# Attention of a decoder trunk on eight cores: split fp32r products replaced by plain fp32, softmax in halves of four heads, and a new order of scores, turning and output projection

**Profiler page.** The page is one execution under the profiler, slowest core; times in us unless marked ns, Lnnn a source line. Parts: engine busy times, 40 slices in busy tenths (PEclk is TensorE's granted clock), DMA queues, the critical chain, the costliest instruction groups (busy, mean ns, idle before and its releaser), DMA issues. The chain is left out here.

```text
span 498.2 us, 7888 instructions; the slowest of 8 cores (495.1 to 498.2 us)
## 1 busy us (share of the span) xinstructions
PE 462.9 (93%) x2796; PEld 393.5 (79%) x2796; DVE 393.9 (79%) x639; ACT 319.9 (64%) x555; POOL 200.8 (40%) x215
## 2 busy tenths in 40 slices
PE   2999999799999999999999999999559899999995
PEld 1899999799999999999999999976256455545552
DVE  3776668577567899999999966688786887888993
ACT  4555567576445688777877644548544787777861
POOL 6534400353232124656555631233100147777770
PEclk9999999899999999999999999999757999999998
DMA  7999997545398888676666685776024699999990
GB/s 193 277 316 307 205 267 232 153 129 170 103 322 251 251 271 250 223 218 213 212 214 209 187 278 187 236 260 187 17 84 133 206 321 330 328 342 311 330 315 26
DMA packets 35467, 112.89 MB, mean 227 GB/s; under 512 B 3609, under 2 KB 9161, under 8 KB 35427
## 3 DMA queue, kind: packets, MB, share of 16 engines
q1 hardware_dynamic: 33072, 110.30, 69.6%
q10 hardware_dynamic: 2227, 2.03, 2.4%
q0 software_dynamic: 128, 0.05, 0.1%
HBM read 110.92 MB, written 1.45 MB: 226 GB/s over the span
## 5 line engine op out<-in xcount | busy, mean ns | idle before, releaser
L828 DVE TENSOR_TENSOR w_l<-raw_a,w_h 128x1024 fp32r<-128x1024 f32 x129 | 158.7, 1247 | 28.3 <-ACT w_h L575 27.5
L1233 PE MATMUL ps<-hn_s,w_h 128*128 128x392 f32 x480 | 143.9, 369 | 0.4
L575 ACT ACTIVATE w_h<-raw_a 128x1024 fp32r<-128x1024 f32 x129 | 132.7, 1048 | 16.9 <-DMA raw_a<-stream 11.8
L1234 PE MATMUL ps<-hn_s,w_l 128*128 128x196 f32 x480 | 121.8, 254 | 0.0
L1234 PEld LDWEIGHTS ps<-hn_s,w_l 128*128 128x128 f32 x480 | 92.5, 193 | 0.0
L1233 PEld LDWEIGHTS ps<-hn_s,w_h 128*128 128x128 f32 x480 | 90.9, 189 | 1.7 <-issue 1.4
L1233 PE MATMUL ps<-act_s,w_h 128*128 128x392 f32 x304 | 89.2, 365 | 1.0 <-DVE w_l L828 0.6
L828 DVE TENSOR_TENSOR w_l<-raw_b,w_h 128x1024 fp32r<-128x1024 f32 x60 | 73.1, 1242 | 13.7 <-ACT w_h L575 13.7
L1234 PE MATMUL ps<-act_s,w_l 128*128 128x196 f32 x304 | 76.7, 252 | 0.0
L575 ACT ACTIVATE w_h<-raw_b 128x1024 fp32r<-128x1024 f32 x60 | 61.2, 1047 | 5.0 <-PE ps L1304 3.0
L511 POOL TENSOR_TENSOR ff_p<-ff_c 128x196 f32<-128x196 f32 x22 | 37.5, 1702 | 56.4 <-ACT ff_c L673 56.4
(11 more groups left out here) (182 smaller groups left out, 797.6 us busy)
## 6 DMA issues: line engine op xcount, KB each, us to landing
raw_a<-stream SPq DMA_DIRECT2D x136, 512.0 KB, 6.3
raw_b<-stream SPq DMA_DIRECT2D x64, 512.0 KB, 6.4
mix_w<-ws_t SPq DMA_DIRECT2D x4, 528.0 KB, 8.9
mix_b<-b_s SPq DMA_DIRECT2D x4, 392.0 KB, 9.7
rel_lines<-line_sb ACTq DMA_DIRECT2D x1, 1138.5 KB, 14.4
h<-x_t SPq DMA_DIRECT2D x8, 130.0 KB, 7.2
bias<-rel_lines ACTq DMA_DIRECT2D x1, 845.2 KB
out<-h SPq DMA_DIRECT2D x2, 138.0 KB
```

The lines of the kernel that those rows point to most:

```text
L575: act.activation(halves(c)[0], raw(c), ACT.Copy).then_inc(hi_split, 1)
L828: dve.tensor_tensor(halves(c)[1], raw(c), halves(c)[0].bitcast(F32), ALU.subtract)\
L1233: pe.matmul(both, stat_h, mov, start=start, stop=False)
L1234: return pe.matmul(both[:, 0], stat_l, mov_h, start=False, stop=stop)
```

**Timings so far.**

| | before |
|---|---|
| time, median of 3 runs | 499.79 us (499.1 to 500.79) |
| the profiled execution's own time | 499.95 us |
| span of the profiled core (eight cores 495.1 to 498.2) | 498.2 us |
| PE busy | 462.9 us, 93% |
| DVE busy | 393.9 us, 79% |
| ACT busy | 319.9 us, 64% |
| split, high part on ACT, one chunk (L575) | 1048 ns |
| split, low part on DVE, one chunk (L828) | 1247 ns |
| moved | 112.89 MB, mean 227 GB/s |

**Computes.**

```python
# D_MODEL 1024, SEQ 512, HEADS 16, KV_HEADS 4, HEAD_DIM 64, WINDOW 128, D_FF 2816, fp32
def swa_mixer(h, w_qkv, q_gain, k_gain, sinks, w_o, rel_bias):
    qkv = h @ w_qkv
    q, k, v = split(qkv)
    q = rms_norm(q, q_gain); k = rms_norm(k, k_gain)      # per head
    scores = einsum('bnqhgd,bnkhd->bnhgqk', q, band(k)) * HEAD_DIM ** -0.5 + bias
    scores = where(valid, scores, -inf)
    m = maximum(max(scores, -1), sink)
    p = exp(scores - m)
    p = p / (sum(p, -1) + exp(sink - m))
    return einsum('bnhgqk,bnkhd->bnqhgd', p, band(v)) @ w_o

def reference(x, ...):
    h = x
    for i in range(2):
        hn = rms_norm(h, mix_norm[i])
        h = h + (sgu_mixer if i == 0 else swa_mixer)(hn, ...)
        h = h + conv_glu_ffn(rms_norm(h, ffn_norm[i]), ...)
    return h
```

**Modification.** Scores, weighing of values, the queries of the second group and the output projection of the second group become plain fp32 matmuls on unsplit data. Their eight weight chunks are no longer split. The chunks of the output projection's first half and the first of the up-projection are split before or within the softmax. Scores raise a semaphore for each tile of two heads; maxima, exponents and scaling go by four heads. TensorE's order changes: the second group's queries and scores come after the turning of the first group's probabilities, and the second group's probabilities are turned inside the first half of the output projection. ScalarE evicts the queries instead of VectorE, and the turned probabilities are copied by both engines. The turned probabilities go to the banks of their own scores, and the output projection to banks 2 and 6. The allocations of the split tiles (`qt_h`, `qt_l`, `k_h`, `k_l`, `v_zh`, `v_zl`, `pt_h`, `pt_l`) become one plain tile each, `hq` and `o_t` are new, and `o_h`, `o_l` keep their first halves.

```diff
 
 
 WHOLE_I = 2
-WHOLE = frozenset(C_UP1 + 4 * f + WHOLE_I for f in range(PAIRS // 2))
+WHOLE = frozenset([C_UP1 + 4 * f + WHOLE_I for f in range(PAIRS // 2)] +
+                  [c + 4 + i for c in (C_Q, C_WO) for i in range(4)])
+WO_BANKS = (2, 6)
 SPLIT = [c for c in range(CHUNKS) if c not in WHOLE]
 SPLITS_BEFORE = [len([s for s in SPLIT if s < c]) for c in range(CHUNKS + 1)]
 
...
+                split_first(min(SPLITS_BEFORE[max(to, 0)] + AHEAD + min(to, 0), len(SPLIT)))
+
+            def through(c):
+                split_first(SPLITS_BEFORE[c + 1])
+
+            def split_first(n):
+
+                while done[0] < n:
...
                 spread_hi(2, m, PC_MIX + KT)
 
 
...
+            def queries(j):
                 half = slice(j * 512, (j + 1) * 512)
-                act.wait_ge(q_evicted, j + 1)
-                act.activation(q_sq[0:NQ, half], q_s[0:NQ, half], ACT.Square).then_inc(q_squared, 1)
-
-            def values(x, t, n):
-                return x[0:n, t, :, 0:3:2, :]
-
-            def turned_q_hi(j):
+                act.wait_ge(chunk_used, C_Q + 4 * j + 4)
+                act.activation(q_s[0:NQ, half], ps[0:NQ, j, :], ACT.Copy, scale=r_col[0:NQ, 2, 2:3]).then_inc(q_evicted, 1)
+                act.activation(q_sq[0:NQ, half], ps[0:NQ, j, :], ACT.Square, scale=r_col[0:NQ, 2, 2:3])\
+                    .then_inc(q_squared, 1)
+
+            def turned_q(j):
                 act.wait_ge(q_turned, j + 1)
-                act.activation(qt_h[:, j, :], ps[:, 4 + j, 0:4 * NQ], ACT.Copy).then_inc(qt_hi, 1)
-
-            advance(C_KV + 4)
-            act.wait_ge(kv_zeroed, 4)
+                act.activation(qt[:, j, :], ps[:, 4 + j, 0:4 * NQ], ACT.Copy).then_inc(qt_placed, 1)
+
+            through(C_Q + 3)
+            act.wait_ge(kv_zeroed, 2)
             for t, n in ((0, P), (1, LAST_KEYS)):
                 act.wait_ge(kv_evicted, t + 1)
                 act.activation(k_sq[0:n, t, :], kv[0:n, t, 0:KV_HEADS * HD], ACT.Square).then_inc(k_squared, 1)
             for t, n in ((0, P), (1, LAST_KEYS)):
-                act.activation(values(v_zh, t, n),
+                act.activation(v_z[0:n, t, :, 0:3:2, :],
                                kv[0:n, t, KV_HEADS * HD:].rearrange("p (c x d) -> p c x d", c=2, x=2), ACT.Copy)\
-                    .then_inc(v_zhi, 1)
-            advance(C_Q + 4)
-
+                    .then_inc(v_placed_z, 1)
+            through(C_WO + 1)
+            queries(0)
+            through(C_WO + 2)
             act.wait_ge(k_turned, 4)
             act.wait_ge(gains_ready, 2)
             for x in range(2):
                 part = slice(x * HD, (x + 1) * HD)
-                act.activation(k_h[part, :, x, :], ps[part, 6, 0:2 * WIN].rearrange("p (c n) -> p c n", c=2), ACT.Copy,
-                               scale=qk_gain[part, :]).then_inc(k_hi, 1)
-            turned_q_hi(0)
-            square_q(0)
-            advance(C_Q + 8)
-            square_q(1)
-            turned_q_hi(1)
-            advance(C_WO + 1)
-
-            def exponents(c, some):
-                act.wait_ge(sink_off, c + 1)
-                for i in some:
+                act.activation(k_t[part, :, x, :], ps[part, 6, 0:2 * WIN].rearrange("p (c n) -> p c n", c=2), ACT.Copy,
+                               scale=qk_gain[part, :]).then_inc(k_placed, 1)
+            turned_q(0)
+            through(C_WO + 3)
+
+            def exponents(c, half):
+                act.wait_ge(sink_off, 2 * c + half + 1)
+                four = slice(8 * c + 4 * half, 8 * c + 4 * half + 4)
+                for i in range(4 * half, 4 * half + 4):
                     head = 8 * c + i
                     act.activation(s[0:NQ, c, i, :], s[0:NQ, c, i, :], ACT.Exp, bias=soft[0:NQ, 1, head:head + 1],
                                    accum_out=soft[0:NQ, 3, head:head + 1]).then_inc(p_exp, 1)
-                if 7 in some:
-                    act.activation(soft[0:NQ, 4, 8 * c:8 * c + 8], soft[0:NQ, 2, 8 * c:8 * c + 8], ACT.Exp)\
-                        .then_inc(sink_exp, 1)
-
...
+                    if i % 4 == 0:
+                        act.activation(soft[0:NQ, 4, four], soft[0:NQ, 2, four], ACT.Exp).then_inc(sink_exp, 1)
+
+            def turned_p(c):
+                act.wait_ge(p_turned, 2 * c + 2)
                 for x in range(2):
...
-            exponents(0, range(8))
-            exponents(1, range(5))
-            turned_p_hi(0)
-            exponents(1, range(5, 8))
-            weighed_hi(0)
-            turned_p_hi(1)
-            weighed_hi(1)
+                    act.activation(pt[:, c, x, 0, :], ps[:, S_BANKS[c][2 * x], 0:4 * NQ], ACT.Copy).then_inc(pt_first, 1)
+
+            exponents(0, 0)
+            exponents(0, 1)
+            queries(1)
+            turned_q(1)
+            turned_p(0)
+            through(C_UP1 + 0)
+            act.wait_ge(o_full, 1)
+            act.activation(o_h[:].rearrange("p k n -> p (k n)"), ps[:, S_BANKS[0][0], 0:4 * NQ], ACT.Copy)\
+                .then_inc(o_hi, 1)
+            exponents(1, 0)
+            exponents(1, 1)
+            through(C_UP1 + 1)
+            turned_p(1)
+            through(C_UP1 + 3)
             for j in range(2):
-                advance(C_WO + 7 + j)
                 act.wait_ge(h1_placed, j + 1)
...
+            dve.tensor_tensor(hq[:], h[:, :, own], colp[:, PC_MIX + KT:PC_MIX + 2 * KT].unsqueeze(2)
+                              .broadcast_to([P, KT, NQ]), ALU.mult).then_inc(q_gained, 1)
+            advance(C_Q + 2 - AHEAD)
             means(2)
...
-            advance(C_Q + 1)
+            through(C_WO + 0)
             dve.wait_ge(rk_ready, 1)
             for t, n in tiles:
                 k_view = by_head(kv[0:n, t, 0:KV_HEADS * HD], KV_HEADS)
                 dve.wait_ge(kv_evicted, t + 1)
                 dve.tensor_tensor(k_view, k_view, k_stat[0:n, 2, 4 * t:4 * t + 4].unsqueeze(2)
                                   .broadcast_to([n, KV_HEADS, HD]), ALU.mult).then_inc(k_scaled, 1)
-            advance(C_Q + 2)
-            evict_q(0)
-            advance(C_Q + 3)
...
-            turned_q_lo(0)
+            through(C_WO + 1)
             means_q(0)
-            advance(C_Q + 4)
...
+            through(C_WO + 2)
+
+            def shift_scores(c, half):
                 dve.wait_ge(rq_ready, c + 1)
-                for i in some:
+                for i in range(4 * half, 4 * half + 4):
 
                     head = 8 * c + i
+                    dve.wait_ge(s_full, 4 * c + i // 2 + 1)
                     dve.scalar_tensor_tensor(out=s[0:NQ, c, i, :],
                                              in0=ps[0:NQ, S_BANKS[c][i // 2], i % 2 * WIN:(i % 2 + 1) * WIN],
                                              scalar=q_stat[0:NQ, 2, head:head + 1], in1=bias[0:NQ, head, :],
                                              op0=ALU.mult, op1=ALU.add).then_inc(s_biased, 1)
 
...
+            def largest(c, half):
+                n = 2 * c + half + 1
+                four = slice(8 * c + 4 * half, 8 * c + 4 * half + 4)
+                dve.wait_ge(s_biased, 4 * n)
+                dve.tensor_reduce(soft[0:NQ, 0, four], s[0:NQ, c, 4 * half:4 * half + 4], AX_X, ALU.max).then_inc(s_max, 1)
+                dve.wait_ge(s_max, n)
+
+                dve.scalar_tensor_tensor(out=soft[0:NQ, 1, four], in0=soft[0:NQ, 0, four], scalar=-1.0,
+                                         in1=negsink[0:NQ, four], op0=ALU.mult, op1=ALU.min).then_inc(m_ready, 1)
+                dve.wait_ge(m_ready, n)
+                dve.tensor_tensor(soft[0:NQ, 2, four], soft[0:NQ, 1, four],
+                                  rowp[0:NQ, PR_SINK + four.start:PR_SINK + four.stop], ALU.add).then_inc(sink_off, 1)
+
+            def scale_p(c, half):
+                four = slice(8 * c + 4 * half, 8 * c + 4 * half + 4)
+                dve.wait_ge(p_exp, 8 * c + 4 * half + 4)
+                dve.wait_ge(sink_exp, 2 * c + half + 1)
+                dve.tensor_tensor(soft[0:NQ, 0, four], soft[0:NQ, 3, four], soft[0:NQ, 4, four], ALU.add).then_inc(den, 1)
+                dve.wait_ge(den, 2 * c + half + 1)
+                dve.reciprocal(soft[0:NQ, 5, four], soft[0:NQ, 0, four]).then_inc(rden, 1)
+                dve.wait_ge(rden, 2 * c + half + 1)
+                p = s[0:NQ, c, 4 * half:4 * half + 4, :]
+                dve.tensor_tensor(p, p, soft[0:NQ, 5, four].unsqueeze(2).broadcast_to([NQ, 4, WIN]), ALU.mult)\
                     .then_inc(p_ready, 1)
 
...
+            def turned_p(c):
+                dve.wait_ge(p_turned, 2 * c + 2)
+                for x in range(2):
+                    dve.tensor_copy(pt[0:LAST_KEYS, c, x, 1, :], ps[0:LAST_KEYS, S_BANKS[c][2 * x + 1], 0:4 * NQ])\
+                        .then_inc(pt_last, 1)
 
             dve.wait_ge(bias_landed, 16)
-            shift_scores(0, range(4))
-            evict_q(1)
-            shift_scores(0, range(4, 8))
-            turned_q_lo(1)
+            shift_scores(0, 0)
+            largest(0, 0)
```

(221 more changed lines are left out.)

38 lines of the change are left out of this document (1 added, 37 removed).

**Forecast.** The prediction took a serial softmax chain, not TensorE's work, as the bound: 10 us earlier, minus 2.9, about 1 and 2, is 4.1, plus 0 to 3 from the clock; 5 likeliest, so 495.0 us, range 490.5 to 500.5.

**Effect.** Faster: a run takes 0.51% less time than it did.

| | before | changed |
|---|---|---|
| time, median | 500.1 us (14 runs) | 497.27 us (14 runs; 496.59 to 498.71) |
| the profiled execution's own time | 499.95 us | 496.62 us |
| spans of the eight cores, profiled execution | 495.1 to 498.2 us | 485.5 to 494.9 us |

The ratio of the times is 0.9949, 95% interval 0.9941 to 0.9957: faster by 0.5%, which is 2.5 us. (Runs in which one die was disturbed as a whole are left out of the ratio.)

What follows compares the result with a forecast made beforehand.

Steps and rivals of the forecast that it cites:

- The serial chain: Softmax, 349 to 382 us: it, not TensorE's work, sets the pace; first turning falls from 365.06 to about 355.
- A plain fp32 chunk: Weight chunks on TensorE: about 1.75 us each against 1.39 split, so 8 chunks add 2.9 us.
- Plain scores and values: Attention scores and weighing of values on TensorE: fp32 there takes about 1 us off the gain.
- TensorE waits about 2 us for the second softmax: Inside the output projection: a new TensorE wait of about 2 us, taken off the gain.
- The clock would rise sooner: TensorE's granted clock: shorter waits may let it rise before 382 us, worth 0 to 3 us.
- the way to the other side: Clock near half through scores, values and projection, plus late loads: 501 us; slower was given 0.18.
- The gain of one core's timeline: Profiled timeline up to the first plain up-projection chunk, at 394.32: its gain of 3 to 8 us, 5 likeliest.
- all shifts as a whole: Behind that chunk TensorE and transfers are full and shift together; the gain lasts if longer-held slots don't delay loads.

**Why the prediction was right, and where its terms were off.**

The kernel became faster by 2.5 us (497.27 us, ratio 0.9949, interval 0.9941 to 0.9957), where 4.8 us and 495.0 us were forecast with a range of 490.5 to 500.5. Direction and mechanism were right; the sizes of several terms were not, and the gain is half of the forecast. The main cause is the broken softmax chain: by the new order the first probabilities are turned at 354.17 instead of 365.06 us on the profiled core, and TensorE waits for them 1.77 instead of 7.25 us. Putting the second queries, scores and maxima back ahead of the first turning, with plain fp32 and the softmax in halves kept, gave 503.67 us. So the order is worth 6.4 us, and the rest of the change without it costs 3.8 us over the kernel before. What kept the gain at half of the forecast is above all TensorE's clock behind the wait that remains: with that wait filled by four matmuls that nobody reads, the changed kernel took 491.34 us.

Point by point:

- **The serial chain binds the stage, and the first turning moves some 10 us, to about 355 us.** Right: 10.9 us, to 354.17 us.
- **A plain fp32 chunk costs about 1.75 us against 1.39, 2.9 us for eight.** Near: two chunks in a row take 3.60 us of the trace, which is 1.72 us for one by their starts, so 2.6 us for eight at full clock.
  The Trainium skill, "FP8 and Floating Point Precision", section "TensorE Precision Notes", says that true fp32 makes four passes through the array. The trace is near that: each plain matmul of 512 columns shows two records, 0.43 us apart by their starts, where split products of the same width start 0.23 us apart. One plain matmul thus takes 0.86 us, 3.7 times one split product.
- **Plain scores and values cost about 1 us.** This term was mis-sized. Four score tiles took 3.04 us before (344.63 to 347.67, at full clock) and take 4.42 us now (344.39 to 348.81), so both groups cost 2.8 us more. Weighing one group took 1.53 us before and takes 1.96 us now at full clock, 0.9 us more for both. That is 3.6 us, not 1.
- **TensorE waits about 2 us for the second softmax inside the output projection.** Less: 0.41 and 0.61 us. That gives back 1 of the 2.6 us missed in the point above.
- **The clock would rise sooner, worth 0 to 3 us, with a half clock as the way to the other side.** The mechanism was the right one and its size the open term. From the first turning to the first plain up-projection chunk a core whose clock stays at full takes 30.5 us, and the one with the longest fall 36.4 us; a fall costs up to 5.9 us. Before, all eight cores fell for long (0.64 to 0.69 from 349 to 382 us). Now they range from 0.79 to 1.00. Measured from the start of the second queries to the plain chunk, the half clock cost the kernel before 3.6 to 6.4 us (4.9 on average, over the 48.5 us of cores that kept full clock once its waits were filled). It costs the changed kernel 0 to 5.9 us (3.1 on average, over 44.4). So the term came to 1.8 us for the mean core and to 0.5 us for the worst one. The way to the other side that was feared, a clock near half through scores, values and into the projection, did come on two cores. It was outweighed by the earlier first turning.
- **The gain of one core's timeline was taken as that of the kernel.** This step failed. The time is that of the slowest of eight. Over the 14 runs of the changed kernel the mean core spans 491.6 us and the slowest of a run 495.6 us on average; over 24 runs of the kernel before, made beside the experiments, they are 495.6 and 497.9 us. So the mean core gained 4.0 us, near the forecast, and the slowest 2.3 us. The spread within a run grew from 4.2 to 8.0 us: the half clock, which every core had for long, is now long on some cores and short or absent on others, and which cores have it changes from run to run. What decides this for a core is not shown. Falls outside the stage add to it: the slowest core of the profiled run was 3.6 us behind the fastest before the first turning, with the half clock near 16 to 24 us and 94 to 100 us.
- **Behind the attention stage all shifts as a whole, and no load comes late.** Nearly right: from the plain chunk to the end the profiled core took 103.9 us before and takes 104.35 us now. Over all eight cores it is 104.3 us before and 104.4 us now on average. ScalarE waits for loads there less than before (0.7 us against 4.1 for the first six buffers).

The rows of the mis-sized term, core 0: the first matmul of the four score tiles and the one that follows the tiles, in the kernel before and then in the changed one.

```profile
344.63 0.92 PE L1452 MATMUL ps<-beyond,ones_r 1*69 1x392 f32 x4
...
347.67 0.39 PE L1302 MATMUL ps<-w_h,hn_s 128*69 128x512 f32 x1
```

```profile
344.39 0.39 PE L1431 MATMUL ps<-beyond,ones_r 1*69 1x392 f32 x1
...
348.81 1.88 PE L1274 MATMUL ps<-raw_b,hq 128*69 128x512 f32 x4
```

At full clock on both sides the change is worth 4.1 us. With extra matmuls in its waits, the kernel before takes 48.5 us from the second queries to the plain chunk on a core that does not fall, and the changed kernel 44.4 us. The first turning then comes 9.2 us earlier and 5.1 us are given back. The forecast summed 10 and 5.9 us, also 4.1. That the two sums are equal is partly luck: the forecast set out from the kernel before at half clock, put plain scores and values 2.6 us too low and the new wait 1 us too high.

Filling the waits of the kernel before did not hold its clock on all cores. With twenty extra matmuls ahead of the first turning and three behind it the kernel took 497.21 us, and four of eight cores fell, at the next wait (1.55 us). The changed kernel has one such wait at this point, and four extra matmuls took the long falls away. That the number of waits makes the difference is likely but was not tested.

The Trainium skill, "TensorE: Matmul & The Clock Gate", section "What's actually happening", says that the throttled clock is the default and that activity releases it. The runs agree: filling a wait of 1.77 us took 5.9 us off, and the same four matmuls put where TensorE was busy anyway left all eight cores with a fall (495.63 us). That last form is still 1.6 us faster than the changed kernel by its median. By the ratios it is 1.0 us, with overlapping intervals. Its mean core is no faster (492.0 against 491.6 us), only the slowest core of a run is (493.8 against 495.6 us, over four runs). How extra work ahead of the wait would shorten the longest fall was not tested and stays open.

**What to carry to other kernels.**

When an order is changed so that TensorE's waits shrink to a few short ones, look at the granted clock of every core, not of one: if it differs from core to core, the time is that of the core that has had the half clock longest, and the mean core's gain is not what the kernel gets. A short wait of known length at the head of dense work can be filled with matmuls into a free bank, which costs nothing while they fit (here 1.7 us of extra work took 5.9 us off the time). Plain fp32 in place of three split products is paid in TensorE's time (1.72 against 1.39 us for a chunk of weights). Here it did not pay by itself: without the new order the kernel was 3.8 us slower than before. Whether the new order needs it was not tested.

**What the runs showed of the hardware.**

- The clock fell to half behind a wait of only 1.77 us, on seven of eight cores of one execution. The wait is followed by twelve transposes in about 1 us, a further wait of 0.35 us and the next transposes and scores. The fall began 0.9 to 3.4 us behind the start of the first turning and lasted differently long: the mean clock over 33 us was 0.79, 0.84, 0.90, 0.95 or 1.00. On cores that run the same instructions with the same waits the difference was up to 5.9 us behind the first turning.
- The fall can wait for the next gap. With the long wait of the kernel before filled, the clock of the slowest core stayed at 1.00 until about 365 us and fell within a wait of 1.53 us.
- One plain fp32 product of 392 columns in place of three fp32r products made a score tile 0.35 us dearer at full clock (0.76 to 1.11 us, each with its one-row mask product).
